# A routed-expert decoder layer on one core: the closing normalization started before the last two scatters, and two splits swapped in the expert loop

## The chip, the cores and the metric

The kernel runs on one core of a Trainium2 chip. The metric is the device time of the whole program in microseconds (us). TensorE does the matmuls (PE in the profile, PEld for its weight loads), ScalarE is ACT, VectorE is DVE, GpSimd is POOL, and SyncE (SP) issues most of the transfers. POOL issues the transfers that go by row indices.

## The reference, cut to what matters

One decoder layer for 1024 prompt tokens and 8 sample tokens of 1024 channels. The first half (gated convolution, windowed attention, output projection) gives x. The second half is a mixture of 32 experts: every token goes to two of the eight experts of one group. The result is then normalized:

```
x = x + hier_moe(rms_norm(x, norm2_g), ...)      # 32 experts, 2 per token
    # per expert: (silu(xb @ w_gate) * (xb @ w_up)) @ w_down, times the token's weight
y_prompt = rms_norm(hp, norm_f_g)
y_sample = rms_norm(hs, norm_f_g)
```

## The kernel before, in words

**Expert stage.** The weights of an expert are six chunks of 1 MB: two of the gate, two of up, two of down. SP streams all 192 chunks through twelve buffers (`e_raw`, L480); each load waits until TensorE has used the chunk that was in its buffer. Every f32 operand is split in two parts that TensorE multiplies at full rate: ACT writes the high part (`e_hi`, L1378), DVE subtracts it to get the low part (`e_lo`, L1967), and three matmuls take the place of one (L1059 to L1061 for gate and up, L1071 for down). An expert works on a list of up to 128 token rows. POOL gathers the rows of expert e+1 (L643), TensorE turns them (L1048), ACT and DVE split the turned rows (`xT_hi` L1389 and `xT_lo` L1978, both in `x_split`). The product of gate and up is formed by DVE (`activate`, L1994), turned (L1081), split again (`a_split`), and multiplied by the down weights. ACT scales the result by the token weights into `y_out` (L1408, `store_rows`), and POOL adds the rows into `summed_rows` in DRAM (L651, `scatter_rows`). A row that appears in two lists is added to twice, so each scatter waits for the one before. Empty places of a list have an index outside the table and are skipped.

The engines run independent instruction streams in the order of the code. In `step_e` the work for chunks is numbered from s, where s to s+3 are gate and up of expert e, s+4 and s+5 the down chunks of expert e-1, s+6 to s+8 the first three chunks of expert e+1. ACT's order is: `store_rows`, split s+3, s+4, silu, `a_split`, split s+5, split s+6, `x_split` of expert e+1, split s+7, s+8. DVE's order is: split s+3, s+4, `a_split`, s+5, s+6, `activate`, `x_split`, s+7, s+8. ACT's split of chunk s may start when the chunk has landed and TensorE has used chunk s-4, as `e_hi` has four places. Expert 31 keeps its output apart (`y_last`), but its down product goes to the same two PSUM banks as that of expert 30, and so TensorE waits (L1109) until ACT has stored the rows of expert 30.

**Closing pass.** After the scatter of expert 31, a branch for lists that overflow 128 rows follows (taken only if `n_ov` is above 0). Then POOL releases SP, which loads the nine row tiles of `summed_rows` into `f_out` (L535; 8 of 128 rows and one of 8). Per tile ACT squares and sums (L1481) and takes the root (L1483), DVE inverts (L2057) and scales by the norm weights (L2058), and SP stores the tile (L538, L540). `f_out` lies where `e_hi` lies, so that it can't be filled during the experts.

Of the kernel before, what the change touches and what calls it, by code (L numbers as in the profile page):

```python
# [23 lines left out]
U32 = mybir.dt.uint32  # L24
# [8 lines left out]
B8 = 8  # L33
# [73 lines left out]
def program(nc, x_prompt, x_sample, cache_conv, cache_k, cache_v, norm1_g, w_in, conv_w, w_conv_out,  # L107
# [11 lines left out]
    with ExitStack() as ctx:  # L119
# [155 lines left out]
        wcol = small("wcol", [1])  # L275
        warm = small("warm", [1])

        e_raw = [at(f"e_raw{i}", RING + 8192 * i if i < 4 else 8192 * (i - 4), [2048]) for i in range(12)]
# [18 lines left out]

        f_out = at("f_out", R5, [NT, D])
        gfb = at("gfb", RING + 8192, [D])
# [70 lines left out]
        rest_done, REST_FROM = h_hi_done, 16  # L370

        f_loaded, F_FROM = e_loaded[0:NT], 16 * 16

# [19 lines left out]
        def _(sp):  # L393
# [124 lines left out]

            sp.wait_ge(e_used, 192)
            sp.dma_start(gfb[:, :], norm_f_g.partition_broadcast(P)).then_inc(gf_loaded, 16)  # L520
            sp.wait_ge(ov_sbuf, 3)
            n_ov = sp.value_load(ov_t[0:1, 2 * OVF:2 * OVF + 1], min_val=0, max_val=OVF)
            with sp.If(n_ov > 0):
# [8 lines left out]
            sp.wait_ge(rows_written, 1)  # L532
            for n in range(NT):
                rows = P if n < 8 else B8
                sp.dma_start(f_out[0:rows, n, :], sum_rows[0:rows, n, :]).then_inc(f_loaded[n], 16)  # L535
            with sp.Fori(0, 8) as n:
                sp.wait_ge(f_done, n + 1)
                sp.dma_start(y_prompt[0, bass.ds(n * P, P), :], f_out[:, bass.ds(n, 1), :].rearrange("p a d -> p (a d)")).then_inc(f_stored, 16)  # L538
            sp.wait_ge(f_done, 9)
            sp.dma_start(y_sample[:, 0, :], f_out[0:B8, 8, :]).then_inc(f_stored, 16)  # L540
            sp.wait_ge(f_stored, 16 * NT)
            sp.wait_ge(states_out, 16 * 7)
# [3 lines left out]
        def _(pool):  # L546
# [138 lines left out]
            pool.wait_ge(ov_sbuf, 3)  # L685
            n_ov = pool.value_load(ov_t[0:1, 2 * OVF:2 * OVF + 1], min_val=0, max_val=OVF)
            for e in range(NE - 2, NE):
                scatter_rows(e)
            pool.wait_ge(scattered, 16 * NE)
            pool.sem_inc(v_free, 1)  # L690
            with pool.If(n_ov > 0):
                with pool.Fori(0, OVF) as i:
                    with pool.If(i < n_ov):
# [19 lines left out]
                        pool.sem_inc(v_free, 1)  # L713
            pool.sem_inc(rows_written, 1)


        @block.tensor
        def _(pe):
# [344 lines left out]

            def chunk_d(s, slot, c, a_hi=aT_hi, a_lo=aT_lo):
                pe.wait_ge(e_lo_done, s + 1)
                for k in range(2):
                    kk = 2 * (c % 2) + k
                    w_h, w_l = e_hi[:, slot % 4, :], e_lo[slot][:, :]
                    for a, w, st in ((a_hi, w_h, kk == 0), (a_hi, w_l, False), (a_lo, w_h, False)):
                        for x in range(2):  # L1070
                            mm = pe.matmul(bank[2 + x][:, :], a[:, kk, :], w[:, 1024 * k + 512 * x:1024 * k + 512 * x + 512],  # L1071
                                           start=st, stop=kk == 3 and a is a_lo)
# [33 lines left out]
            def down_e(e, s, slot):  # L1106
                pe.wait_ge(aT_lo_done, e + 1)
                if not isinstance(e, int) or e > 0:
                    pe.wait_ge(y_stored, e)  # L1109
                last = isinstance(e, int) and e == NE - 1  # L1110
                parts = (last_hi, last_lo) if last else (aT_hi, aT_lo)
                chunk_d(s, slot, 0, *parts)
# [47 lines left out]
        def _(act):  # L1160
# [238 lines left out]
            def store_rows(e, s_end, first=False):  # L1399
# [3 lines left out]
                if not first and not last:  # L1403
                    act.wait_ge(scattered, e * 16)
                dst = y_last if last else y_out
                act.wait_ge(wl_loaded, e * 16 + (WL_FROM + 16))
                for x in range(2):
                    ins = A.activation(dst[:, 512 * x:512 * x + 512], bank[2 + x][:, :], ACT.Copy, scale=wl[:, e:e + 1] if isinstance(e, int) else wl[:, bass.ds(e, 1)])  # L1408
                ins.then_inc(y_stored, 1)

            def step_e(e, par, s, base, uses, first=False):
# [64 lines left out]

            A.activation(warm[:, :], eps[:, :], ACT.Sqrt)
            for n in range(NT):
                rows = P if n < 8 else B8
                act.wait_ge(f_loaded[n], F_FROM + 16)  # L1480
                A.activation(f_junk[0:rows, :], f_out[0:rows, n, :], ACT.Square, accum_out=ssq[0:rows, n:n + 1]).then_inc(f_sq, 1)  # L1481
                act.wait_ge(f_sq, n + 1)
                A.activation(rms[0:rows, n:n + 1], ssq[0:rows, n:n + 1], ACT.Sqrt, bias=eps[0:rows, 0:1], scale=1.0 / D).then_inc(f_root, 1)  # L1483


        @block.vector
        def _(dve):
# [509 lines left out]
            def step_e(e, par, s, base):  # L1997
# [4 lines left out]
                sp_(5)  # L2002
                sp_(6)
                activate(e, s + 4)
                if isinstance(e, int) and e == NE - 1:
                    a_split(e)
                    sp_(7)
                    return
                x_split(e + 1, 1 - par)
                sp_(7)  # L2010
                sp_(8)
# [12 lines left out]
            step_e(31, 1, 184, 4)  # L2024


            n_ov = dve.value_load(ov_t[0:1, 2 * OVF:2 * OVF + 1], min_val=0, max_val=OVF)
            n0 = step.n
            with dve.If(n_ov > 0):
                with dve.Fori(0, OVF) as i:  # L2030
                    with dve.If(i < n_ov):
# [11 lines left out]
                        V.tensor_copy(v_aT[:, :, :], bank[6][:, :].rearrange("p (k t) -> p k t", k=4)).then_inc(v_aT_done, 1)  # L2043

            dve.wait_ge(gf_loaded, 16)

            final = Steps(dve, final_step)

            def rows_of(n):
                return P if n < 8 else B8

            def finish(n):
                r = rows_of(n)
                dve.wait_ge(f_root, n + 1)
                final.after(V.reciprocal(rms[0:r, n:n + 1], rms[0:r, n:n + 1]))  # L2057
                V.scalar_tensor_tensor(f_out[0:r, n, :], f_out[0:r, n, :], rms[0:r, n:n + 1], gfb[0:r, :], ALU.mult, ALU.mult).then_inc(f_done, 1)  # L2058


            for n in range(NT):
                finish(n)

# [26 lines left out]
```

## Time and profile before

| what | us |
|---|---|
| time of three runs: median (lowest to highest) | 1686.56 (1684.54 to 1686.68) |
| time of the profiled execution | 1685.97 |
| its span on the core | 1684.4 |
| TensorE busy | 1614.4 (96%) |
| VectorE busy | 1104.5 (66%) |
| ScalarE busy | 845.2 (50%) |
| GpSimd busy | 230.0 (14%) |

The profile tells of one execution. Its own time is 1.6 us above its span. Times within the trace are counted from the start of the span. A share of busy time is an average over the whole span; the questions of this change are about the last 100 us and about one step of the expert loop, so the views of single stretches are of more use.

### The profile page before, as it was taken

The page shows a single profiled execution, that of the slowest core. Times are in us where ns is not written, and L with a number is a line of the kernel's source. Part 1 is how long each engine was busy: PE and PEld are TensorE (multiplying, and loading weights), DVE is VectorE, ACT ScalarE, POOL GpSimd, SP SyncE. Part 2 cuts the span into 40 slices and gives each one's busy share as a digit, 9 for nine tenths or more (in the row PEclk, how much of TensorE's full clock was granted, in tenths as well). Part 3 has the DMA queues.
Part 4 walks back from the last instruction along what each step waited for, and adds up shares of the span by engine and source line. Part 5 has one row for each costly group of instructions (what it writes and reads, how often), then busy time and mean ns, then how long its engine had stood idle before and what let it go on. Part 6 is the DMA issues. An engine that isn't in the chain of part 4 may idle for free.

```text
span 1684.4 us, 26202 instructions
## 1 busy us (share of the span) xinstructions
PE 1614.4 (96%) x9427; PEld 1471.8 (87%) x9427; DVE 1104.5 (66%) x1967; ACT 845.2 (50%) x1234; POOL 230.0 (14%) x245
## 2 busy tenths in 40 slices
PE   5999999999999999999999999799999999999992
PEld 4999999999999999999999887688888888877781
DVE  5332588888887232114214576898998998888893
ACT  6011366666665321122112211678778788778773
POOL 1111011110110000000000111322122122232310
PEclk9999999999999999999999999799999999999996
DMA  5252111111112111141113712999999999999956
GB/s 150 72 135 81 55 51 51 50 48 39 50 50 88 30 39 50 50 139 50 50 50 128 290 73 82 360 389 379 371 375 377 378 375 383 367 374 367 362 217 224
DMA packets 131856, 305.30 MB, mean 181 GB/s; under 512 B 30403, under 2 KB 92079, under 8 KB 106935
## 3 DMA queue, kind: packets, MB, share of 16 engines
q1 hardware_dynamic: 115415, 267.76, 43.4%
q0 software_dynamic: 16384, 36.76, 7.5%
q8 instruction: 37, 0.61, 0.2%
q14 instruction: 20, 0.16, 0.0%
HBM read 282.81 MB, written 40.41 MB: 192 GB/s over the span
## 4 chain that ended last, share of the span: by engine, by line
PE 87%; DMA 8%; DVE 3%; issue 1%; ACT 1%; SPq 0%; DVEq 0%; ACTq 0%; POOLq 0%
PE bank L725 10%; PE bank L727 9%; PE bank L726 9%; PE bank L1071 8%; PE bank L1059 6%; PE bank L1061 6%; PE bank L1060 5%; PE bank L871 5%; PE bank L873 5%; PE bank L872 5%; DMA e_raw<-in_w_e_gate_dram 5%; PE bank L1019 2%; PE bank L1021 2%; PE bank L1023 2%; PE bank L832 2%; DMA e_raw<-in_w_e_down_dram 1%
## 5 line engine op out<-in xcount | busy, mean ns | idle before, releaser
L1967 DVE TENSOR_TENSOR e_lo<-e_raw,e_hi 128x2048 fp32r<-128x2048 f32 x192 | 433.3, 2288 | 55.6 <-ACT e_hi L1378 40.6
L1378 ACT ACTIVATE e_hi<-e_raw 128x2048 fp32r<-128x2048 f32 x192 | 364.5, 1921 | 49.0 <-DMA e_raw<-in_w_e_gate_dram 22.2
L1167 ACT ACTIVATE w_hi<-w_raw 128x1024 fp32r<-128x1024 f32 x68 | 71.6, 1055 | 323.7 <-DMA w_raw<-in_w_in_dram 179.5
L1493 DVE TENSOR_TENSOR w_lo<-w_raw,w_hi 128x1024 fp32r<-128x1024 f32 x68 | 83.2, 1224 | 201.9 <-ACT w_hi L1167 201.8
L1059 PE MATMUL bank<-e_hi,xT_hi 128*128 128x512 f32 x512 | 205.4, 401 | 3.2 <-DVE xT_lo L1978 3.2
L725 PE MATMUL bank<-h_hi,w_hi 128*128 128x344 f32 x624 | 202.9, 325 | 1.1 <-DVE h_lo L1512 1.1
L1061 PE MATMUL bank<-e_hi,xT_lo 128*128 128x512 f32 x512 | 201.8, 394 | 0.0
L1060 PE MATMUL bank<-e_lo,xT_hi 128*128 128x512 f32 x512 | 201.1, 393 | 0.0
L726 PE MATMUL bank<-h_lo,w_hi 128*128 128x344 f32 x624 | 200.1, 321 | 0.0
L727 PE MATMUL bank<-h_hi,w_lo 128*128 128x344 f32 x624 | 200.1, 321 | 0.0
L871 PE MATMUL bank<-h_hi,w_hi 128*128 128x344 f32 x576 | 190.2, 330 | 0.0
L873 PE MATMUL bank<-h_hi,w_lo 128*128 128x344 f32 x576 | 184.2, 320 | 0.0
L872 PE MATMUL bank<-h_lo,w_hi 128*128 128x344 f32 x576 | 184.1, 320 | 0.0
L725 PEld LDWEIGHTS bank<-h_hi,w_hi 128*128 128x128 f32 x624 | 118.2, 189 | 5.0 <-issue 3.5
L1059 PEld LDWEIGHTS bank<-e_hi,xT_hi 128*128 128x128 f32 x512 | 96.2, 188 | 25.8 <-issue 5.6
L727 PEld LDWEIGHTS bank<-h_hi,w_lo 128*128 128x128 f32 x624 | 118.2, 189 | 0.0
L726 PEld LDWEIGHTS bank<-h_lo,w_hi 128*128 128x128 f32 x624 | 118.0, 189 | 0.0
L1061 PEld LDWEIGHTS bank<-e_hi,xT_lo 128*128 128x128 f32 x512 | 96.2, 188 | 23.0
L1060 PEld LDWEIGHTS bank<-e_lo,xT_hi 128*128 128x128 f32 x512 | 96.1, 188 | 20.9
L872 PEld LDWEIGHTS bank<-h_lo,w_hi 128*128 128x128 f32 x576 | 108.7, 189 | 0.0
L871 PEld LDWEIGHTS bank<-h_hi,w_hi 128*128 128x128 f32 x576 | 108.5, 188 | 0.0
L873 PEld LDWEIGHTS bank<-h_hi,w_lo 128*128 128x128 f32 x576 | 108.2, 188 | 0.0
(351 smaller groups left out, 3162.5 us busy)
## 6 DMA issues: line engine op xcount, KB each, us to landing
e_raw<-in_w_e_gate_dram SPq DMA_DIRECT2D x64, 1024.0 KB
e_raw<-in_w_e_up_dram SPq DMA_DIRECT2D x64, 1024.0 KB
e_raw<-in_w_e_down_dram SPq DMA_DIRECT2D x64, 1024.0 KB
w_raw<-in_w_in_dram SPq DMA_DIRECT2D x104, 256.0 KB, 3.3
a_spill<-y_sb POOLq DMA_DIRECT2D x8, 516.0 KB, 4.1
a_raw<-a_spill SPq DMA_DIRECT2D x2, 2064.0 KB, 13.2
x_tok<-in_x_prompt_dram SPq DMA_DIRECT2D x4, 1024.0 KB, 11.1
w_raw<-in_w_attn_out_dram SPq DMA_DIRECT2D x32, 128.0 KB, 3.0
```

The lines of the kernel that those rows point to most:

```text
L725: pe.matmul(out, wh, xh, start=i == 0, stop=False)
L726: pe.matmul(out, wh, xl, start=False, stop=False)
L727: mm = pe.matmul(out, wl, xh, start=False, stop=i == len(pairs) - 1)
L871: pe.matmul(DN[c][:, 0:CH], w_hi[:, (s + 1) % 3, k, :], h_hi[:, k, cols], start=k == 0, stop=False)
L872: pe.matmul(DN[c][:, 0:CH], w_hi[:, (s + 1) % 3, k, :], h_lo[:, k, cols], start=False, stop=False)
L873: mm = pe.matmul(DN[c][:, 0:CH], w_lo[:, (s + 1) % 3, k, :], h_hi[:, k, cols], start=False, stop=k == KT - 1)
L1059: pe.matmul(out, xT_hi[:, par, kk, :], wh, start=kk == 0, stop=False)
L1060: pe.matmul(out, xT_hi[:, par, kk, :], wl, start=False, stop=False)
L1061: mm = pe.matmul(out, xT_lo[:, par, kk, :], wh, start=False, stop=kk == KT - 1)
L1071: mm = pe.matmul(bank[2 + x][:, :], a[:, kk, :], w[:, 1024 * k + 512 * x:1024 * k + 512 * x + 512], start=st, stop=kk == 3 and a is a_lo)
L1378: A.activation(e_hi[:, slot % 4, :], e_raw[slot][:, :], ACT.Copy).then_inc(e_hi_done, 1)
L1967: V.tensor_tensor(e_lo[slot][:, :], e_raw[slot][:, :], e_hi[:, slot % 4, :].bitcast(F32), ALU.subtract).then_inc(e_lo_done, 1)
```

## The change

**Expert loop.** In `step_e` the split of chunk s+6 is moved on ACT behind `x_split` of expert e+1, and on DVE behind `activate` and `x_split`. For expert 31 it is moved on DVE behind `activate` alone.

**Expert 31.** Its down product goes to banks 4 and 5, and the wait for the rows of expert 30 is dropped.

**Closing pass.** `f_out` moves to the place that `x2` had, which is free during the experts. SP waits until chunk 187 is split, the scatters of experts 0 to 29 have landed, and then loads the eight 128-row tiles. ACT loads the table of the root ahead of `store_rows(30)`, handles tiles 0 to 3, then `store_rows(31)`, then tiles 4 to 7. POOL lets the scatters of experts 30 and 31 go only after all eight tiles are loaded. When both have landed it gathers the rows of the two lists from `summed_rows` into `xg`; ACT and DVE normalize them as they did the tiles; and POOL writes them over the rows of `y_prompt` with two indirect stores, the first after the eight tile stores have landed, the second after the first. DVE works out their row numbers (`output_rows`). The tile of the 8 sample rows is loaded after the last scatter. If lists overflow, the whole pass is done again inside the branch.

```diff
+            sp.wait_ge(e_hi_done, 188)
+            sp.wait_ge(sums_begun, 16 * NT + 16)
+            sp.wait_ge(scattered, 16 * (NE - 2))
+            for n in range(8):
+                load_sums(n)
+            for n in range(8):
+                sp.wait_ge(f_done, n + 1)
+                sp.dma_start(y_prompt[0, P * n:P * n + P, :], f_out[:, n, :]).then_inc(f_stored, 16)
+            sp.wait_ge(scattered, 16 * NE)
+            load_sums(8)
...
+            for n in range(8):
+                pool.wait_ge(f_loaded[n], F_FROM + 16)
             for e in range(NE - 2, NE):
                 scatter_rows(e)
             pool.wait_ge(scattered, 16 * NE)
+            for b in range(2):
+                pool.indirect_dma_start(out=xg[:, b, :], out_offset=None, in_=sum_dram,
+                                        in_offset=bass.IndirectOffsetOnAxis(ap=gidx[:, NE - 2 + b:NE - 1 + b], axis=0),
+                                        bounds_check=ROWS - 1, oob_is_err=False).then_inc(late_gathered[b], 16)
+            pool.wait_ge(f_stored, 16 * 8)
+            for b in range(2):
+                pool.wait_ge(f_done, 9 + b)
+                if b == 1:
+                    pool.wait_ge(late_stored, LATE_STORED_FROM + 16)
+                pool.indirect_dma_start(out=y_prompt[0], out_offset=bass.IndirectOffsetOnAxis(ap=late_idx[:, b:b + 1], axis=0),
+                                        in_=xg[:, b, :], in_offset=None, bounds_check=S - 1, oob_is_err=False).then_inc(late_stored, 16)
+            pool.wait_ge(late_stored, LATE_STORED_FROM + 32)
...
             def step_e(e, par, s, base, uses, first=False):        # ACT
                 a_split(e - 1)
                 sp_(5)
-                sp_(6)
                 if isinstance(e, int) and e == NE - 1:
+                    sp_(6)
                     sp_(7)
                     return
                 x_split(e + 1, 1 - par)
+                sp_(6)
                 sp_(7)
                 sp_(8)
...
+            A.activation(warm[:, :], eps[:, :], ACT.Sqrt)
             store_rows(30, 190)
+            for n in range(4):
+                act.wait_ge(f_loaded[n], F_FROM + 16)
+                rows_root(n, n)
             store_rows(31, 192)
+            for n in range(4, 8):
+                act.wait_ge(f_loaded[n], F_FROM + 16)
+                rows_root(n, n)
+            for b in range(2):
+                act.wait_ge(late_gathered[b], LATE_FROM + 16)
+                root(xg[:, b, :], late_ss[:, b:b + 1], late_ss[:, b:b + 1], 8 + b)
+            act.wait_ge(f_loaded[8], F_FROM + 16)
+            rows_root(8, 10)
```

## Rows read from the trace of the kernel before

**Rows 1.** The page: span and part 1, busy time of an engine and its share

```profile
span 1684.4 us, 26202 instructions
PE 1614.4 (96%) x9427; PEld 1471.8 (87%) x9427; DVE 1104.5 (66%) x1967; ACT 845.2 (50%) x1234; POOL 230.0 (14%) x245
```

**Rows 2.** Busy time by window; the last two columns are DMA share and GB/s

```profile
1311.00:1347.00 36.00, 36.00 (x171) 29.61 (x170) 32.57 (x21) 28.80 (x24) 7.28 (x6) 1.00 1.00 383
...
1620.00:1632.00 12.00, 12.00 (x58) 9.96 (x57) 10.97 (x8) 10.10 (x9) 1.84 (x1) 1.00 0.31 123
...
1638.00:1639.00 1.00, 1.00 (x6) 0.78 (x6) 0.87 (x2) 0.28 (x1) 0.00 (x0) 1.00 0.06 25
1639.00:1640.00 1.00, 1.00 (x6) 0.83 (x5) 1.00 (x1) 0.56 (x1) 0.00 (x0) 1.00 0.00 0
...
1664.00:1680.00 16.00, 0.00 (x0) 0.00 (x0) 12.29 (x18) 12.11 (x27) 0.00 (x0) 0.50 1.02 404
```

**Rows 3.** Who waited for whom on PE in the expert stage: total, times, longest

```profile
PE bank L1059 <- DVE xT_lo L1978: 3.2, 5, 1.2
```

**Rows 4.** Timeline of one step of the loop: start, length, engine, line, operation

```profile
1310.71 1.03 PE L1048 MATMUL bank<-tab,xg 128*128 128x128 f32 x8
...
1311.78 1.09 ACT L1389 ACTIVATE xT_hi<-bank 128x512 fp32r<-128x512 f32 x2 [1.74 <-PE bank L1048]
...
1312.75 3.73 ACT L1378 ACTIVATE e_hi<-e_raw 128x2048 fp32r<-128x2048 f32 x2
...
1314.71 4.49 DVE L1967 TENSOR_TENSOR e_lo<-e_raw,e_hi 128x2048 fp32r<-128x2048 f32 x2 [0.20 <-ACT e_hi L1378]
...
1316.90 0.19 PEld L1059 LDWEIGHTS bank<-e_hi,xT_hi 128*128 128x128 f32 x1
```

**Rows 5.** Timeline of a late step, in which ACT waits for a chunk

```profile
1584.22 1.92 ACT L1378 ACTIVATE e_hi<-e_raw 128x2048 fp32r<-128x2048 f32 x1 [2.21 <-DMA e_raw<-in_w_e_gate_dram]
...
1588.38 1.08 DVE L1994 TENSOR_TENSOR act_sb<-sg,bank 128x512 f32<-128x512 f32 x1
1589.32 1.26 DVE L1978 TENSOR_TENSOR xT_lo<-bank,xT_hi 128x512 fp32r<-128x512 f32 x2
...
1590.71 0.50 PE L1059 MATMUL bank<-e_hi,xT_hi 128*128 128x512 f32 x1 [1.23 <-DVE xT_lo L1978]
```

**Rows 6.** Timeline of the last three scatters and what releases them

```profile
1629.84 1.84 POOL L651 DMA_INDIRECT summed_rows<-y_out,gidx  x1 [13.06 <-ACT y_out L1408]
...
1646.49 0.70 PE L1071 MATMUL bank<-e_hi,last_hi 128*128 128x512 f32 x2 [1.40 <-issue]
...
1647.20 1.58 POOL L651 DMA_INDIRECT summed_rows<-y_out,gidx  x1 [15.52 <-ACT y_out L1408]
...
1652.31 1.26 ACT L1408 ACTIVATE y_last<-bank,wl 128x512 f32<-128x512 f32 x2 [5.92 <-PE bank L1071]
...
1654.33 1.55 POOL L651 DMA_INDIRECT summed_rows<-y_last,gidx  x1 [5.55 <-ACT y_last L1408]
```

**Rows 7.** The chain of work that ended last, its last pieces: start, length, what

```profile
1654.33 6.08 DMA summed_rows<-y_last,gidx
...
1660.75 3.82 DMA f_out<-summed_rows
...
1666.38 1.28 DVE f_out L2058
...
1677.51 1.27 DVE f_out L2058
```

**Rows 8.** Timeline of the first two gathers and the load that waits for both

```profile
1063.88 1.07 POOL L643 DMA_INDIRECT xg<-normed_rows,gidx  x1 [7.12 <-DVE gidx L1926]
...
1070.53 0.34 SPq L480 DMA_DIRECT2D e_raw<-in_w_e_down_dram  x1
```

**Rows 9.** DMA issues of POOL's queue: count, KB each, median us to landing

```profile
a_spill<-y_sb POOLq DMA_DIRECT2D x8, 516.0 KB, 4.1
...
out_dram<-u_out POOLq DMA_DIRECT2D x1, 32.0 KB, 2.1
```

More of the change, by code:

```diff
@@ L529, in _ @@
                             sp.dma_start(dst[:, :, :], w[0][bass.ds(ex, 1)].rearrange("e (p k) f -> p (e k) f", p=P)).then_inc(v_loaded, 16)
[L532 to L541, printed above, removed]
+                sp.wait_ge(rows_written, 1)
+                for n in range(NT):
+                    load_sums(n)
+                for n in range(8):
+                    sp.wait_ge(f_done, n + 12)
+                    sp.dma_start(y_prompt[0, P * n:P * n + P, :], f_out[:, n, :]).then_inc(f_stored, 16)
+                sp.wait_ge(f_done, 20)
+                sp.dma_start(y_sample[:, 0, :], f_out[0:B8, 8, :]).then_inc(f_stored, 16)
+                sp.wait_ge(f_stored, 32 * NT)
             sp.wait_ge(states_out, 16 * 7)
@@ L686, in _ @@
             n_ov = pool.value_load(ov_t[0:1, 2 * OVF:2 * OVF + 1], min_val=0, max_val=OVF)
+            for n in range(8):
+                pool.wait_ge(f_loaded[n], F_FROM + 16)
             for e in range(NE - 2, NE):
@@ L1474, in _ @@
                         ins.then_inc(v_y, 1)
[L1477 to L1483, printed above, removed]
+                A.activation(warm[:, :], eps[:, :], ACT.Sqrt)
+                for n in range(NT):
+                    act.wait_ge(f_loaded[n], F_FROM + 32)
+                    rows_root(n, n + 11)
         @block.vector
@@ L2024, in _, with output_rows, scale_rows, finish @@
             step_e(31, 1, 184, 4)
+            late = Steps(dve, final_step)
+            def output_rows():
+                f, q, n, g = lst_f[:, 0:2], lst_f[:, 2:4], lst_g[:, 0:2], lst_g[:, 2:4]
+                late.after(V.tensor_copy(f, gidx[:, NE - 2:NE]))
+                late.after(V.tensor_scalar(q, f, 1.0 / NT, -4.0 / NT, ALU.mult, ALU.add))
+                late.after(V.tensor_copy(late_idx[:, :], q))
+                late.after(V.tensor_copy(q, late_idx[:, :]))
+                late.after(V.scalar_tensor_tensor(n, q, -float(NT), f, ALU.mult, ALU.add))
+                late.after(V.tensor_scalar(g, n, float(NT), 1.0, ALU.is_ge, ALU.mult))
+                late.after(V.tensor_tensor(q, q, g, ALU.add))
+                late.after(V.scalar_tensor_tensor(n, g, -float(NT), n, ALU.mult, ALU.add))
+                late.after(V.scalar_tensor_tensor(n, n, float(P), q, ALU.mult, ALU.add))
+                late.after(V.tensor_scalar(g, f, float(ROWS), float(NOROW), ALU.is_ge, ALU.mult))
+                late.after(V.tensor_tensor(n, n, g, ALU.add))
+                late.after(V.tensor_copy(late_idx[:, :], n))
+            def scale_rows(rows, root, count):
+                r = rows.shape[0]
+                dve.wait_ge(f_root, count + 1)
+                late.after(V.reciprocal(root, root))
+                V.scalar_tensor_tensor(rows, rows, root, gfb[0:r, :], ALU.mult, ALU.mult).then_inc(f_done, 1)
+            def finish(n, count):
+                r = P if n < 8 else B8
+                scale_rows(f_out[0:r, n, :], rms[0:r, n:n + 1], count)
+            output_rows()
+            dve.wait_ge(gf_loaded, 16)
+            for n in range(8):
+                finish(n, n)
+            for b in range(2):
+                scale_rows(xg[:, b, :], late_ss[:, b:b + 1], 8 + b)
+            finish(8, 10)
             n_ov = dve.value_load(ov_t[0:1, 2 * OVF:2 * OVF + 1], min_val=0, max_val=OVF)
@@ L2043, in _ @@
                         V.tensor_copy(v_aT[:, :, :], bank[6][:, :].rearrange("p (k t) -> p k t", k=4)).then_inc(v_aT_done, 1)
[L2047 to L2062, printed above, removed]
+                for n in range(NT):
+                    finish(n, n + 11)
 _INS = ["x_prompt", "x_sample", "cache_conv", "cache_k", "cache_v", "norm1_g", "w_in", "conv_w", "w_conv_out",
```

44 lines of the change are left out of this document (32 added, 12 removed).

## The prediction, made before the changed kernel ran

> **What bounds the kernel now.** I read the page first. It says that TensorE is busy 96% of a span of 1684.4 us [rows 1], which suggests that only TensorE's work matters. The views of single stretches tell it better, and they divide the end of the kernel in three.
>
> The busy time by window shows that in the expert stage the transfers are as full as TensorE: between 1311 and 1347 TensorE has no idle time and the DMA share is 1.00 at 383 GB/s [rows 2]. Between 1620 and 1632 the share is 0.31, so most of the 16 engines have run out of weights while a few still carry a backlog. That backlog ends at about 1639: the share is 0.06 up to 1639 and 0.00 after it [rows 2].
>
> The waits of TensorE over the same stage come to 3.2 us in five waits, all for `xT_lo` [rows 3]. The timeline of such a step shows why: ACT waited 2.21 us for a chunk, and `activate` and `x_split`, which stand behind that chunk on DVE, came late, until TensorE had lost 1.23 us [rows 5].
>
> After the experts the chain of waits is one of transfers: the last scatter from 1654.33 takes 6.08 us, the first tile load from 1660.75 takes 3.82 us, and then DVE's nine pieces up to 1678.8 [rows 7]. But DVE isn't the bound there. From 1664 to 1680 the DMA share is 1.02 at 404 GB/s [rows 2]: nine tiles of 0.52 MB (the last is small) are loaded and stored, 8.4 MB at 404 GB/s, 20.8 us, and this fills the time from about 1662 to the end at 1684.4. So the closing pass is bound by bytes, and TensorE's end at about 1652.3 [rows 6] is followed by 32 us of transfers.
>
> **The change part by part: the swapped splits.** In the step where TensorE never waits, the turned rows are ready at 1311.74 and ACT splits them from 1311.78 for 1.09 us. The next chunk split starts at 1312.75 and the low part of that chunk on DVE at 1314.71 [rows 4]. Today this chunk is s+7, since s+6 was split while TensorE was still at work on expert e. After the change this place is taken by s+6, which TensorE wants first. Two low parts take 4.49 us, so one ends at 1314.71 + 2.25 = 1316.96. TensorE starts on it at 1316.90 today [rows 4]. With 0.1 us from DVE's end to the weight load (1589.32 + 1.26 = 1590.58 to 1590.71 [rows 5]) the start moves to 1317.06: 0.16 us late at most, in each of some 20 steps, 3 us in all. The queue behind is ACT's s+7 and s+8 and the next `store_rows`: they shift by one split, 1.9 us, and ACT has 36.00 - 28.80 = 7.2 us idle in two experts [rows 2]. DVE has 3.4 us idle in two experts [rows 2]. It is the tight one: it now waits for the turned rows and for `e_hi` of s+6 instead of having s+6 behind it. I take this as still fitting, because `activate` moves up into the place that s+6 leaves.
>
> In the five late steps the swap returns what was lost: in rows 5 the chunk landed at 1584.22 and its low part ended about 1588.5, so TensorE could start 2.1 us before 1590.71; the five waits return at most 3.2 us [rows 3]. The two effects, +3 and -3.2, cancel within TensorE. Neither reaches the end, as follows.
>
> **Expert 31 in other banks.** TensorE's idle 1.40 us before 1646.49 goes [rows 6], and `activate` ahead of the last splits gives perhaps 0.4 us more. With up to 1.1 us of the 3.2 kept, TensorE ends at 1649 to 1650.5, not at 1652.3. What hides this gain is the new rule that the scatters of experts 30 and 31 wait for the tile loads, below. So it counts zero; without that rule it would be worth 2 to 3 us.
>
> **Closing pass.** What goes is the bound by bytes: loads and stores of 8.4 MB no longer follow the last scatter. What is late next is a chain of transfers one at a time. I add it up from the scatter of expert 29, as this is what SP waits for:
>
> - Scatter 29 is issued at 1629.84 [rows 6] and the transfers fall silent at 1639 [rows 2]: it lands at about 1638.8, 9.0 us after its issue. It waits for `y_out`, which stands on ACT behind splits of landed chunks, so I move it by nothing (at most 1 us either way). SP issues the first load at 1638.9.
> - First tile in 3.8 us [rows 7]: 1642.7. Seven more at 0.524 MB / 404 GB/s = 1.30 us [rows 2]: all loaded at 1651.8. The new loads meet no weights.
> - POOL needs 0.8 us from a signal to the transfer (1652.31 + 1.26 = 1653.57 to 1654.33 [rows 6]): scatter 30 starts at 1652.6. The price of a scatter is 6.1 us on an idle queue [rows 7] and 9.0 us beside a backlog [rows 2, 6]. Here it runs beside the tile stores. ACT does its first four tiles at 1.4 us each from about 1644.7, so stores queue from about 1648 and their 4.2 MB take 10.4 us behind the loads, until about 1662 or later. I take 9.0, since the stretch is loaded: 1661.6. (Ends: 6.1 and, as the backlog of rows 2 was on a few engines only, 12.)
> - 0.8, then scatter 31, mostly alone: 6.7 (6.1 to 9.0): 1669.1. Before the change this was 1654.33 + 6.08 = 1660.4. The gate costs 8.7 us.
> - 0.8, then the gather. The first two gathers of the stage were issued at 1063.88 and both had landed at 1070.5, with the second issued 1.4 us after the first [rows 8]: 5.2 us for one, with small list writes beside them. The lower end is the 2.1 us of a 32 KB transfer [rows 9]. I take 4.6, near the row of its own kind: 1674.5.
> - Root and scaling, from landing to finished tile: 1660.75 + 3.82 = 1664.57 to 1666.38 + 1.28 = 1667.66 [rows 7], 3.1: 1677.6. The second list is 1.4 us behind and is covered by the first one's store.
> - 0.8, then the indirect store, which no row shows. Nearest are 2.1 us for 32 KB and 4.1 us for 516 KB, plain, on the same queue [rows 9], and 6.1 us for the scatter that also adds [rows 7]. Some 65 of 128 rows are real (2064 assignments over 32 lists), so I take 3.5: 1681.9. The second store waits for the first: 0.8 + 3.5: 1686.2.
> - 0.5 us to the end (landing of scatter 31 to SP's next issue took 0.3 us [rows 7]): 1686.7.
>
> Against 1684.4 that is 2.3 us more. What lies beside this chain: the eight tiles (ACT is through at about 1657, behind `store_rows(31)` at about 1650); the table load, in ACT's wait for chunk 189; the twelve small steps of `output_rows` on DVE, before the first root; and the sample tile, whose load, root and store end about 1683.5. ACT's `store_rows(31)` stands behind four roots, and POOL waits for it; it is ready 10 us before POOL asks. SP's stores stand behind nothing but `f_done`.
>
> The Trainium skill ("DMA: Bandwidth & Descriptors", Anatomy of one DMA) gives about 2.0 us plus bytes over 436 GB/s for a transfer of POOL's queue. For 512 KB that is 3.2 us, an estimate, and the chain would end 0.6 us sooner with it for both stores. The rows disagree with it for the scatter, which takes 6.08 us alone, and there the row decides. The same page, rings and completion order) says that each engine serves its queues in turn, a whole packet at a time; the 9.0 us of scatter 29 beside weights agree with that, and it speaks against putting scatter 30 beside the stores.
>
> **Size.** The chain ends 2.3 us after the old span. Added to the profiled execution's 1685.97 this is 1688.3. That execution lies 0.6 us under the median of the runs shown, 1686.56, to which I add the same 2.3: 1688.9.
>
> **Rivals.** *The short transfers are short (faster).* If scatter 30 isn't held up by the stores (6.1), scatter 31 takes 6.1, the gather 3.5 and the stores 2.1 each, the chain loses 2.9 + 0.6 + 1.1 + 2.8 = 7.4 us and gives 1681.5. For it: those are the prices of an idle queue. Against it: the stores of eight tiles are due just then.
>
> *The indirect store is as slow as a scatter (slower).* Both scatter rows by index to DRAM. At 6.1 us each instead of 3.5, twice, one behind the other, the time is 1688.9 + 5.2 = 1694.1. It decides for "slower" from 3.5 + (3.4 - 2.3)/2 = 4.1 us per store. For it: the only indirect write of rows in the trace costs 6.08. Against it: that one also reads and adds.
>
> *The swap starves DVE.* If TensorE waits 0.3 us in each of 30 steps, 9 us, less the 3.2 returned and the 1 us of slack that `y_out` of expert 29 has, every term above moves by 4.8 us: 1693.7. For it: DVE has only 3.4 us idle in 36. Against it: the count above gives 0.16.
>
> *It doesn't do what it says.* If lists overflowed, the pass would be run twice, for some 20 us. The trace has no load of the overflow buffers, so the branch isn't taken.
>
> **How the numbers follow.** A measurement of this kernel can tell about 0.2%, 3.4 us. The forecast has 0.45: 0.37 of it within 3.4 us, 0.08 above. The short transfers have 0.20 (0.17 faster, 0.03 same). The slow store has 0.25 (0.20 slower, 0.05 same). The starved DVE has 0.10 (0.09 slower, 0.01 same). That is 0.17 faster, 0.46 same, 0.37 slower. The range goes from 1683.0, which takes in part of the short transfers, to 1695.0, which takes in the slow store. The likeliest case alone reaches from 1686 to 1692.
>
> **What would show it.** First tile load issued near 1638.9 and all landed near 1652; scatter 30 from 1652.6 and longer than 6.1 us; scatter 31 landed near 1669; indirect stores of about 3.5 us at 1678 and 1683; TensorE's end before 1651 with no effect; in the loop, waits of TensorE under 0.2 us per expert, and none for `xT_lo`. I am wrong if the loads start well before 1638, if the scatters take 6 us beside the stores, if POOL's transfers overlap, or if TensorE's last matmul moves past 1654.

## The result, and the profile after

The changed kernel takes 1689.86 us, the median of ten runs (1688.22 to 1692.04), against 1685.26 us before (ten runs, 1683.18 to 1688.38). The ratio is 1.0027, with an interval of 1.0018 to 1.0035: 4.6 us slower, between 3.0 and 5.9. The forecast was 1688.9 us and 2.3 us more than before. So the time lies inside the range, 1.0 us from the forecast, but the change cost twice what the sum gave, and just more than the 3.4 us that the prediction called "the same". The profiled execution of the changed kernel took 1692.02 us; it is one of its longest. Single executions of one kernel differ by up to 5 us here, and part of that lies ahead of the experts. TensorE turns the rows of the third list (L1048, L1082 in the changed kernel) from 1093.4 us on in one trace and from 1097.2 in another; So below kernels are compared by their ratios, and within a trace only intervals are read, some of them from this third turn of rows.

The page of the changed kernel, its span and part 1 (columns as in [rows 1]):

```profile
span 1690.5 us, 26196 instructions
PE 1615.6 (96%) x9427; PEld 1469.8 (87%) x9427; DVE 1110.9 (66%) x1983; ACT 839.1 (50%) x1240; POOL 245.9 (15%) x249
```

Against [rows 1] almost nothing has moved, except that GpSimd is busy 16 us longer (the last section shows why its scatters take more). The page can't tell where 4.6 us came from. The chain of waits can. These are its last pieces in the changed kernel (start, length, what):

```profile
1649.76 1.26 ACT y_last L1442 x2
1651.02 0.65 issue
1651.66 7.78 DMA summed_rows<-y_out,gidx
...
1660.25 6.65 DMA summed_rows<-y_last,gidx
...
1667.70 4.41 DMA xg<-summed_rows,gidx
...
1672.14 1.16 ACT f_junk L1498 x2
...
1673.64 0.17 DVE late_ss L2102
...
1673.84 1.30 DVE xg L2103
...
1676.02 4.88 DMA out_dram<-xg,late_idx
...
1681.77 0.98 POOL out_dram L721
```

The reader is to see two things. First, this is the chain of single transfers that the prediction added up, in the same order. (Before 1651.66 the view follows ACT; what really released scatter 30 is the eighth tile load. In all seven kernels with the new pass the scatter starts 1.07 us after that load has landed. `y_last` bears no such relation to it: ACT finished it 0.65 us before the scatter here, and 0.3 us or more after the scatter's start in experiments 4 and 9.) Second, the view stops at 1682.75, though the span goes on to 1690.5. What fills the rest isn't an operation of the kernel. It shows when one asks for the instructions of L119, the line to which the program's closing instructions are put down (count, shortest/median/longest in ns, first and last start):

```profile
L119 POOLq EVENT_SEMAPHORE  x2: 17/17/17, 1690.3 to 1690.4; - x2
...
L119 SPq COMPARE_BRANCH  x1: 38/38/38, 1685.2 to 1685.2; - x1
L119 POOLq DRAIN  x1: 4971/4971/4971, 1685.3 to 1685.3; - x1
```

GpSimd ends its program with a DRAIN of 4.97 us. It can't begin before the second indirect store has landed at 1684.97, because POOL waits for that, and the program ends when it is through. The same line of the kernel before:

```profile
L119 POOLq DRAIN  x1: 4644/4644/4644, 1660.8 to 1660.8; - x1
```

It took 4.64 us there too, but from 1660.8 on, after POOL's last instruction. It was over at 1665.4, with 19 us of loads and stores still to come.

The transfers of the closing pass themselves, by SP's timeline (a group of issues has its first start and the time to its last one):

```profile
1637.71 4.03 SPq L525 DMA_DIRECT2D f_out<-summed_rows  x8
...
1647.67 10.76 SPq L538 DMA_DIRECT2D out_dram<-f_out  x8
...
1666.92 0.34 SPq L525 DMA_DIRECT2D f_out<-summed_rows  x1
...
1678.61 0.28 SPq L543 DMA_DIRECT2D out_dram<-f_out  x1
```

And busy time by window, with the columns of [rows 2]:

```profile
1642.00:1650.00 8.00, 6.63 (x29) 5.06 (x27) 7.48 (x19) 7.18 (x17) 0.00 (x0) 1.00 1.03 416
1652.00:1660.00 8.00, 0.00 (x0) 0.00 (x0) 5.52 (x8) 4.34 (x11) 1.27 (x1) 0.50 1.02 352
1660.00:1668.00 8.00, 0.00 (x0) 0.00 (x0) 0.00 (x0) 0.00 (x0) 1.85 (x2) 0.50 0.36 107
```

The tile loads fill the transfer engines beside TensorE's last matmuls; scatter 30 runs while the tile stores fill them (1.02); after 1660 they carry little. So the change did what it was built for: the 8.4 MB that bounded the old end [rows 2] no longer do. What replaced them is one engine's queue of small transfers, each of which waits for the one before.

### The profile page after: what moved, and what is told of

It reads as the page before. It is cut to its first block, busy times and chain, and to the rows that moved or that the text cites. A ratio compares the mean times of both kernels' runs of the same rounds, so it can differ in the third digit from the quotient of the medians.

```text
span 1690.5 us, 26196 instructions
## 1 busy us (share of the span) xinstructions
PE 1615.6 (96%) x9427; PEld 1469.8 (87%) x9427; DVE 1110.9 (66%) x1983; ACT 839.1 (50%) x1240; POOL 245.9 (15%) x249
## 3 DMA queue, kind: packets, MB, share of 16 engines
q0 software_dynamic: 16960, 37.66, 7.6%
## 4 chain that ended last, share of the span: by engine, by line
PE 92%; DMA 3%; DVE 2%; ACT 1%; issue 1%; POOL 0%; SPq 0%; POOLq 0%; DVEq 0%; ACTq 0%
PE bank L1105 10%; PE bank L759 9%; PE bank L761 9%; PE bank L760 9%; PE bank L1093 7%; PE bank L1095 7%; PE bank L1094 7%; PE bank L905 5%; PE bank L907 5%; PE bank L906 5%; PE bank L1053 2%; PE bank L1082 2%; PE bank L1055 2%; PE bank L1057 2%; PE bank L866 2%; PE bank L857 1%
## 5 line engine op out<-in xcount | busy, mean ns | idle before, releaser
L2021 DVE TENSOR_TENSOR e_lo<-e_raw,e_hi 128x2048 fp32r<-128x2048 f32 x192 | 428.7, 2285 | 16.1 <-ACT e_hi L1412 16.0
L1412 ACT ACTIVATE e_hi<-e_raw 128x2048 fp32r<-128x2048 f32 x192 | 358.6, 1919 | 3.9 <-DMA e_raw<-in_w_e_down_dram 2.4
```

The source lines that it names most:

```text
L1412: A.activation(e_hi[:, slot % 4, :], e_raw[slot][:, :], ACT.Copy).then_inc(e_hi_done, 1)
L2021: V.tensor_tensor(e_lo[slot][:, :], e_raw[slot][:, :], e_hi[:, slot % 4, :].bitcast(F32), ALU.subtract).then_inc(e_lo_done, 1)
```

## The experiments

Every experiment was timed against the kernel before. What is said "against the changed kernel" is worked out from the two ratios.

### 1. Only the swapped splits

The kernel before, with this alone:

```diff
             sp_(5)                          # ACT; on DVE the same, with activate ahead
-            sp_(6)
             x_split(e + 1, 1 - par)
+            sp_(6)
             sp_(7)
```

> The kernel before with the swapped splits alone. Theory: in the trace of the changed kernel TensorE waits about 0.1 us per expert for the low part of chunk s+6, where it had none, but loses none of the 3.2 us for xT_lo, and its last turn of rows starts 1.7 us earlier than before. In the kernel before the end hangs on TensorE's end, so all of this should reach the end, with 0.3 us from activate ahead of the last splits: 1.5 to 2.0 us less than before (about -0.1%). Rival: the weights' last landing sets the end of the stage and nothing is gained (0). Rival of my prediction: DVE starves, and it is 3 us or more slower.

Measured: 1683.08 us, 0.9985 (0.9976 to 0.9994), 2.6 us faster (1.0 to 4.0), where 1.5 to 2.0 was expected. TensorE's waits in the expert stage:

```profile
PEld bank L1059 <- DVE e_lo L1968: 6.4, 28, 0.3
...
PEld bank L1059 <- DVE xT_lo L1979: 0.2, 1, 0.2
```

The 3.2 us in five waits for `xT_lo` [rows 3] are gone. In their place come 28 waits of the weight loads of 0.23 us, one in nearly each step. By the sums of this view alone the swap would cost TensorE 3.4 us; the time says that it gains. The two are told apart by the distance between the turn of the first list and that of the last (matmuls of one line: count, shortest/median/longest, first and last start). First the kernel before:

```profile
L1048 PE MATMUL bank<-tab,xg x256: 270/273/421, 1068.7 to 1621.2; 128*128 128x128 f32 x128
```

and then with the swap alone:

```profile
L1048 PE MATMUL bank<-tab,xg x256: 270/273/421, 1067.0 to 1616.8; 128*128 128x128 f32 x128
```

That is 552.5 and 549.8 us for the same 31 steps: 2.7 us less within the loop. Some 0.3 of it lies in the first two steps, whose length differs by up to 1.2 us among the twelve traces; the rest is the swap's.

### 2 and 3. Only the other banks, and both

The kernel before, with expert 31's product in banks 4 and 5 and without TensorE's wait; and the same with the swap.

```diff
-                if not isinstance(e, int) or e > 0:
+                if not last and (not isinstance(e, int) or e > 0):
                     pe.wait_ge(y_stored, e)
-                parts = (last_hi, last_lo) if last else (aT_hi, aT_lo)
+                parts = (last_hi, last_lo, 4) if last else (aT_hi, aT_lo)
...
-                dst = y_last if last else y_out
+                dst, b0 = (y_last, 4) if last else (y_out, 2)
```

> The kernel before with expert 31's down product in banks 4 and 5, alone. Theory: the wait of 1.40 us before TensorE's last down product goes and nothing takes its place, so the last scatter and all behind it come 1.4 us earlier. Rival: the low part of the last chunk, ready on DVE only at 1645.9, takes its place, and the gain is 0.5 us or none.

Measured: 1684.78 us, 0.9996 (0.9987 to 1.0005). That is 0.7 us less, and can't be told from nothing; 1.4 was expected. The scatter ahead is what the expectation left out:

```profile
1645.08 5.95 DMA summed_rows<-y_out,gidx
1651.14 0.70 issue
1651.84 5.88 DMA summed_rows<-y_last,gidx
```

Scatter 31 now waits for scatter 30, which lands 0.81 us ahead of its start, and not for TensorE. With the same 5.95 and 0.81 us after 1647.20 in [rows 6], it could have started at 1653.96 in the kernel before, an estimate, and it did start at 1654.33: the most that the banks alone could bring was 0.4 us.

> The kernel before with both of these and the old closing pass. Theory: the two add up, TensorE ends about 3.5 us earlier (as it does in the changed kernel) and the old closing pass follows it: 3.3 us less than before, 0.2% under it and about 8 us under the changed kernel. Rival: the gains overlap, and it is 2 us or less.

Measured: 1682.62 us, 0.9980 (0.9971 to 0.9989), 3.4 us faster than before and 0.47% under the changed kernel. This beats both: it is the change without its closing pass. The chain of its end:

```profile
1646.14 6.18 DMA summed_rows<-y_out,gidx
...
1653.12 6.41 DMA summed_rows<-y_last,gidx
...
1659.87 3.83 DMA f_out<-summed_rows
```

The last scatter starts 1.2 us earlier than in [rows 7], though the third turn of rows came 1.6 us later in this execution, and the old pass follows behind it.

### 4. Only the closing pass (with the other banks)

The changed kernel with `sp_(6)` back in its old place on both engines.

```diff
                 sp_(5)
+                sp_(6)
...
                 x_split(e + 1, 1 - par)
-                sp_(6)
                 sp_(7)
```

> The changed kernel with the old order of splits in the loop; new closing pass and banks kept. Theory: the closing pass hangs on the landing of expert 29's scatter, which was at 1637.6 in the changed kernel and at 1638.8 before; the swap is worth 1.1 us there, so this is 1 us above the changed kernel and 5.5 us above the kernel before. Rival: the landing of that scatter is set by the backlog of weights and not by the splits, and it equals the changed kernel within 0.3 us.

Measured: 1692.81 us, 1.0041 (1.0027 to 1.0054): 2.4 us above the changed kernel, where 1 was expected, but the two intervals overlap. In the trace the first tile load starts 542.6 us after the third turn of rows, against 541.4 to 542.0 in the six kernels that have the swap and the new pass: the 1 us of the expectation is there, and the rest of the 2.4 isn't shown. The closing pass with the banks costs about 7 us (4.5 to 9.1) without the swap, and the swap makes up for a part of it.

### 5. The kernel before, with GpSimd's end delayed

This is the test of the theory that GpSimd's last instruction costs 4.6 us wherever it isn't covered. Nothing is moved but the point at which POOL may end:

```diff
             pool.sem_inc(rows_written, 1)
+            pool.wait_ge(f_stored, 16 * NT)
```

> The kernel before, in which GpSimd at its end also waits until all nine tiles are stored. It moves no data in that time. Theory: GpSimd's closing DRAIN takes 4.6 to 5.0 us whenever it starts (4.64 before, from 1660.8, beside the closing pass; 4.97 after, from 1685.3, with nothing beside it). Then this kernel is 4.6 to 5.0 us slower than before, and the DRAIN starts at about 1684.1. Rival: the DRAIN waits for something that a recent indirect transfer leaves behind; here the last one is 23 us old, so the DRAIN is short (under 0.5 us) and the time is that of before.

Measured: 1689.98 us, 1.0032 (1.0020 to 1.0044), 5.2 us slower (3.4 to 7.4).

```profile
L119 POOLq DRAIN  x1: 4644/4644/4644, 1681.0 to 1681.0; - x1
```

This is the plainest result of the study. The work of the kernel is that of before, GpSimd's last indirect transfer had landed 24 us before the DRAIN began, and still the program is longer by about one DRAIN. A rival held that the DRAIN was long only because a transfer had just been made; it falls.

### 6. The changed kernel, with GpSimd's end moved forward

POOL doesn't wait for its own last store (SP still does):

```diff
-            pool.wait_ge(late_stored, LATE_STORED_FROM + 32)
-            pool.sem_inc(v_free, 1)
             with pool.If(n_ov > 0):
+                pool.wait_ge(late_stored, LATE_STORED_FROM + 32)
+                pool.sem_inc(v_free, 1)
```

> The changed kernel, in which GpSimd doesn't wait for its own second indirect store unless lists overflow (SyncE still does). Theory: the DRAIN is of fixed length and starts at about 1682.8 instead of 1685.3, the end comes 2.4 us earlier, about 1687.4. Rival: the DRAIN ends about 5 us after the last transfer of GpSimd has landed, whenever it begins: no change against the changed kernel, and the DRAIN is 7.4 us long.

Measured: 1688.81 us, 1.0022 (1.0013 to 1.0031), some 0.8 us under the changed kernel, with intervals that overlap. The last store lands at 1683.57, and:

```profile
L119 POOLq DRAIN  x1: 7588/7588/7588, 1680.3 to 1680.3; - x1
```

That is 2.6 us longer than in the changed kernel: it begins as soon as POOL has issued the store, and ends at 1680.3 + 7.6 = 1687.9, 4.3 us after the landing. The expected 2.4 us weren't there: the DRAIN waits for transfers that are still out and then takes most of its time again. A wait in the program can be dropped, but this one can't be passed.

### 7. The changed kernel, with the tile stores behind the scatters

SP issues the eight tile stores only after scatter 31, to take them away from scatter 30.

```diff
+            sp.wait_ge(scattered, 16 * NE)
+            load_sums(8)
             for n in range(8):
                 sp.wait_ge(f_done, n + 1)
                 sp.dma_start(y_prompt[0, P * n:P * n + P, :], f_out[:, n, :]).then_inc(f_stored, 16)
-            sp.wait_ge(scattered, 16 * NE)
-            load_sums(8)
```

> The changed kernel with the eight tile stores held back until the last scatter has landed. Theory: the scatter of expert 30 took 7.8 us instead of 6.1 and that of expert 31 6.65 because the stores ran beside them; both fall to about 6.1, scatter 31 lands 2.3 us earlier; the stores then take 10.4 us from there, to about 1675.5, and slow the two gathers by 1 to 2 us; the first late store is then held by neither. In sum 0 to 1.5 us less than the changed kernel. Rival: the scatter is slower for another reason than the stores, and its length stays at 7.8; then the time is 1 to 3 us more.

Measured: 1694.33 us, 1.0057 (1.0044 to 1.0071), about 5 us above the changed kernel, a miss in the time. GpSimd's timeline shows a hit and the miss:

```profile
1651.67 1.59 POOL L671 DMA_INDIRECT summed_rows<-y_out,gidx  x1 [20.75 <-ACT y_last L1442]
1658.31 1.55 POOL L671 DMA_INDIRECT summed_rows<-y_last,gidx  x1 [5.04 <-DMA summed_rows<-y_out,gidx]
1665.23 1.07 POOL L713 DMA_INDIRECT xg<-summed_rows,gidx  x1 [5.37 <-DMA summed_rows<-y_last,gidx]
...
1680.76 1.01 POOL L721 DMA_INDIRECT out_dram<-xg,late_idx  x1 [13.11 <-DMA out_dram<-f_out]
1684.86 0.99 POOL L721 DMA_INDIRECT out_dram<-xg,late_idx  x1 [3.08 <-DMA out_dram<-xg,late_idx]
```

Scatter 30 took 5.8 us instead of 7.8, so the stores do cost it 2 us. But the indirect stores must come after the tile stores whose rows they mend, and so POOL waited 13.11 us for `f_out` to be stored. The expectation had left out that wait. On an idle queue each indirect store took 3.2 us to land.

### 8. The second indirect store set free

It writes to a buffer of its own and doesn't wait for the first.

```diff
-                if b == 1:
-                    pool.wait_ge(late_stored, LATE_STORED_FROM + 16)
-                pool.indirect_dma_start(out=y_prompt[0], out_offset=...
+                pool.indirect_dma_start(out=y_prompt[0] if b == 0 else aside, out_offset=...
```

> The changed kernel, in which the second indirect store writes its rows to a buffer of its own in DRAM instead of to y_prompt, and so doesn't wait for the first. The rows of expert 31's list in y_prompt are then not repaired. Theory: the one-at-a-time rule costs what the second store stands behind the first: it would start at about 1678.4 instead of 1681.8 and the end comes 3.3 us earlier, about 1686.5. Rival: two stores at once share the queue's work and the second takes that much longer: under 1 us of gain.

Measured: 1687.49 us, 1.0020 (1.0011 to 1.0029), about 1.2 us under the changed kernel instead of 3.3, with intervals that overlap.

```profile
1672.46 1.01 POOL L720 DMA_INDIRECT out_dram<-xg,late_idx  x1 [5.74 <-DVE xg L2102]
1674.53 1.44 POOL L720 DMA_INDIRECT aside<-xg,late_idx  x1 [1.05 <-DVE xg L2102]
```

With the wait gone, the second store is held by its own rows: DVE has them scaled 2.1 us after the first list's. It then took 4.2 us, beside the first. The two overlap for 1.45 us of the 3.2 that were expected.

### 9. The changed kernel with the old banks

The product of expert 31 goes to banks 2 and 3 again, and TensorE waits for `y_stored` again: the diff of experiment 2, taken back.

> The changed kernel with expert 31's down product back in the banks of expert 30, with its wait. Theory: the scatter of expert 30 waits for the tile loads and not for y_last, so TensorE may end 1.4 us later and nothing moves: within 0.3 us of the changed kernel, 0.27% above the kernel before. Rival: y_last is late for ACT's tiles 4 to 7 and with them for the tile stores, and 1 to 1.4 us reach the end.

Measured: 1688.93 us, 1.0028 (1.0016 to 1.0039), the ratio of the changed kernel. A wait of TensorE is put back, and the time doesn't notice.

### 10. The changed kernel without the two indirect stores

```diff
-            pool.wait_ge(f_stored, 16 * 8)
-            for b in range(2):
-                pool.wait_ge(f_done, 9 + b)
...
-            pool.wait_ge(late_stored, LATE_STORED_FROM + 32)
```

> The changed kernel without the two indirect stores into y_prompt and the waits for them: the rows of the last two lists are gathered and normalized but not written. It prices them. Theory: GpSimd's DRAIN then starts at about 1670 and is over by 1675 beside the rest; the end is the landing of the sample rows' store, 1681.1 in the changed kernel, plus 0.4: 9 us less than the changed kernel and 4.4 us less than the kernel before (0.26% under it). Rival: the DRAIN isn't of fixed length and stays on the path, and it is 5 us less or fewer than the changed kernel.

Measured: 1680.85 us, 0.9978 (0.9968 to 0.9988), 3.5 us faster than before and 8.2 us under the changed kernel. Here too GpSimd's end was looked at:

```profile
L119 POOLq DRAIN  x1: 10072/10072/10072, 1666.7 to 1666.7; - x1
```

It began with two gathers still out, was the longest of all, and ended at 1676.8, ahead of the span's end at 1679.3. So it cost nothing. The two stores and the DRAIN behind them are worth these 8.2 us. But the kernel is no faster than experiment 3, which has the old closing pass (0.9978 against 0.9980), though it leaves the rows of two lists unwritten. So what it gains over the kernel before is the gain of the swap and the banks, and nothing of the early pass is left over that these intervals can show. The single traces lean its way (from the third turn of rows to the end 584.4 us here, 586.6 in experiment 3), but the gate on the scatters takes most of what the pass saves: counted in the same way, scatter 31 lands at 570.3 us here and at 562.4 in experiment 3.

## Why the prediction was right, and where it was off

**The sum, term by term.** Forecast, and what the changed kernel's trace shows:

| term | forecast | measured |
|---|---|---|
| first tile load issued | 1638.9 | 1637.7 |
| from there to scatter 30's start | 13.7 | 14.0 |
| scatter 30 | 9.0 | 7.8 |
| reaction, scatter 31 | 7.5 | 7.5 |
| reaction, gather | 5.4 | 5.2 |
| root and scaling | 3.1 | 3.0 |
| reaction, first indirect store | 4.3 | 5.8 |
| reaction, second indirect store | 4.3 | 4.1 |
| from its landing to the end | 0.5 | 5.5 |
| end of the span | 1686.7 | 1690.5 |

**The end: the step that failed.** "0.5 us to the end" was worked out from SP, which reacts to a landing in 0.3 us [rows 7]. But SP isn't the engine that ends last when POOL's own transfer is the last one. The DRAIN of 4.64 us stood in the trace of before, hidden, and the prediction didn't look there. For TensorE's earlier end the prediction did name what hides it. The same question put to POOL's end would have found the DRAIN under the old pass, which ran on for 19 us behind it. Experiment 5 shows this cost by itself, 5.2 us, and in experiment 6 starting it early gained 0.8 us, with intervals that overlap, and not 2.4.

**Scatter 30 beside the stores: right mechanism, price 1.2 us too high.** The prediction argued that transfers beside it would hold it up, and the runs bear that out: 7.8 us beside the stores in the changed kernel (7.1 to 8.1 in the six kernels that have them there), 5.8 without them in experiment 7. Nine came from scatter 29, whose backlog was of weights.

**The first indirect store: 3.5 forecast, 4.9 measured.** The second took 3.2, and so did both in each of experiments 4, 7 and 9. The first differs in one thing, told in the last section, and needn't do so in every execution. The Trainium skill's form ("DMA: Bandwidth & Descriptors", Anatomy of one DMA), 2.0 us plus the bytes over 436 GB/s, gives 3.2 us for the 512 KB of all 128 rows, an estimate. That agrees in the number, but not all these bytes move: GpSimd's queue carries 37.66 MB in the changed kernel and 37.22 in experiment 10, 0.22 MB for one store. For these the form gives 2.5 us, an estimate too, and the trace has 3.2. The rival of the slow store (6.1) is out: no indirect store took over 4.9 us.

**The swap: the cost was right, the return too small.** The starts of the turns, step by step, give the period of an expert. Before, it is 17.93 us on average wherever TensorE has no wait, and in the eight late steps from 1472 to 1620 it is 18.5: 148.3 us for 8, 4.8 us over 8 x 17.93. In the changed kernel it is 18.03 on average, in the late steps too. So the swap costs 0.10 us in each of 29 steps, 2.9 us where 0.16 in some 20 steps, 3, was forecast, and it returns 4.8 us where "at most 3.2" was. The bound of 3.2 was read from the waits of TensorE's matmuls alone [rows 3]. The waits of its weight loads were left out, which the view of before puts down to "issue". They are in the main the same standstills, seen one instruction earlier and longer (1.65 us where [rows 5] has 1.23):

```profile
PEld bank L1059 <- issue: 5.6, 6, 1.6
```

The waits in the changed kernel:

```profile
DVE xT_lo L2032 <- ACT xT_hi L1423: 26.0, 31, 1.3
DVE act_sb L2048 <- PE bank L1095: 11.7, 29, 0.5
...
PEld bank L1093 <- DVE e_lo L2021: 6.2, 28, 0.3
```

The first row is what the swap asks of DVE: it waits 26.0 us for `xT_hi` where it waited 1.7 before, as it has nothing to do behind `activate`. The third is all that reaches TensorE, so the starved DVE falls as a rival. The net is 1.9 us in the loop by these sums. The other traces bear it out: from the third turn of rows to the last it is 524.0 to 524.9 us in the four kernels with the old order and 522.5 to 523.0 in the eight with the new one. The 2.6 and 2.4 us of experiments 1 and 4 agree with it within their intervals.

**The loads.** They began 1.2 us early. The prediction moved scatter 29 by nothing, "at most 1 us either way"; here it was issued at 1628.3, 1.5 us before that in [rows 6]. Counted from the third turn of rows it starts at 532.0 to 532.5 us in the eight kernels with the swap and at 533.5 to 534.3 in the four without, and of that its own length takes a part back (9.3 us to landing in the changed kernel, 8.9 in experiment 4). So a gain of the loop does reach the end, where the prediction had said that neither effect of the swap would: it had them cancel. By these counts the swap is worth some 1 us there, and the loads' 1.2 are in the main its own.

**TensorE's end hidden.** It ends at 1648.6, just ahead of the 1649 to 1650.5 of the forecast, and experiment 9, which puts the wait back, shows that its 1.4 us are worth nothing here. The 2 to 3 us that it "would be worth without that rule" go with the 3.4 of experiment 3, in which swap and banks meet the old pass; but most of that is the swap, since the banks alone gave 0.7, and that not surely. By experiment 2 the term was too high even without the gate: scatter 31 would have waited for scatter 30.

**The other rivals.** The short transfers (1681.5) needed 6.1 for scatter 30 and 2.1 for the stores; the runs gave 7.8 and 3.2 to 4.9. The overflow branch wasn't taken.

**Why the point was near all the same.** By single spans the errors are -1.2 for the loads, -1.2 for scatter 30, +1.4 for the first store, +5.0 for the end, and -0.2 for the rest: +3.8. The forecast of 1688.9 lies 1.0 us from the measured median, but the profiled execution is 2.2 us above its own median, and the runs of before have a median 1.3 us lower in ten than in three. The first store has a part in that: it took 4.9 us in this execution, 1.6 more than the 3.2 of three other kernels. So the total came near by luck in part: the loads and scatter 30 were forecast 2.4 us too long, which paid for half of the missing 5.0. The cleaner measure is the difference: 2.3 forecast, 4.6 measured.

## What to carry to other kernels

Ask of every engine what it does after its last instruction, and what covers that; an end that costs nothing under a long pass costs its full length once that engine becomes the last, so look first whether the last transfer of a program has to be GpSimd's. Work taken off a bound of bytes and turned into a chain of dependent transfers costs 4 to 9 us a link here, with the reaction: count the links before the bytes. And when a change holds several parts, time them apart: here a gain of 3.4 us stood hidden under a loss of 8, and the last experiment shows that even without its late stores the new pass is no faster than the old one.

## What the runs showed of the hardware that I had not expected

**GpSimd's closing DRAIN has a price of its own.** It took 4.64 us in the kernel before and in experiments 1, 2, 3 and 5, and 4.97 in the changed kernel and in experiments 4, 7, 8 and 9. With transfers out it is longer, 7.59 and 10.07 us, and ends 4.3 us after the last of them lands. The other engines' end about when their own last work does. In the kernel before, TensorE's took 3.22 us, up to 1652.3, where its last matmul ends, VectorE's 1.31 us, up to 1678.8, where its last scaling ends, and those of ScalarE and SyncE 0.32 and 0.01 us. GpSimd's took its 4.64 us in experiment 5 with nothing of its own left to wait for. What it does in that time no run shows.

**A two-input operation on VectorE makes GpSimd's issue longer.** The scatters, shortest/median/longest in ns, first of the kernel before and then of the changed one:

```profile
L651 POOL DMA_INDIRECT summed_rows<-y_out,gidx x31: 1576/1597/2600, 1104.3 to 1647.2; - x31
```

```profile
L671 POOL DMA_INDIRECT summed_rows<-y_out,gidx x31: 1607/2637/2651, 1105.3 to 1651.7; - x31
```

The instruction is the same and takes 1.0 us more in most steps. It comes with the swap: the median is 2.64 us in experiments 1 and 9, which have it, and 1.60 in experiment 4, which hasn't. What the swap changes is what DVE does when the scatter starts. In the step of [rows 4] DVE's low parts end at 1319.2 and go on at 1320.76, and the scatter, at 1319.72 for 1.59 us, starts in the gap. In the changed kernel there is no gap; DVE's timeline of that step:

```profile
1318.42 8.89 DVE L2021 TENSOR_TENSOR e_lo<-e_raw,e_hi 128x2048 fp32r<-128x2048 f32 x4
```

and GpSimd's:

```profile
1321.72 2.64 POOL L671 DMA_INDIRECT summed_rows<-y_out,gidx  x1 [5.35 <-ACT y_out L1442]
```

The second of the four low parts ends at about 1322.9, 1.1 us after the scatter's start, and 1.1 + 1.6 is about what the issue takes. It isn't the swap as such: ten scatters of the kernel before, most of them late, start under a low part too, hence its longest of 2.60 us. In all twelve traces 285 scatters start while a two-input operation of DVE runs. All but one of them end 1.45 to 1.51 us after that operation does, whether they take 1.6 us or 2.7. The 99 that start without one take 1.55 to 1.60 us. The first indirect store shows the same:

```profile
1675.88 1.28 DVE L2103 SCALAR_TENSOR_TENSOR xg<-xg,late_ss,gfb 128x1024 f32<-128x1024 f32 x1
1676.02 2.04 POOL L721 DMA_INDIRECT out_dram<-xg,late_idx  x1 [5.90 <-DVE xg L2103]
```

DVE got in 0.14 us ahead, and POOL took 2.04 us instead of the 1.0 of the second store and of experiments 4, 7 and 9; DVE ends at 1677.16, and 0.90 us later POOL does, nearly a full issue. The store landed 4.88 us after its start, not 3.2, of which the issue explains 1.0. Experiment 6 has it again: DVE at 1674.69, the store at 1674.98 for 1.89 us, its end 0.90 us after DVE's, and so has the second store of experiment 8 (1.44 us, 0.87 after DVE's end). Two places don't fit, and in both DVE had started no more than 0.1 us ahead: the first store of experiment 8 (DVE at 1672.37, POOL at 1672.46 for 1.01 us) and scatter 30 of experiment 4 (DVE at 1651.77, POOL at 1651.86 for 1.57 us). There POOL took no longer, and it was DVE that took 1.35 us for its 1.28. The Trainium skill ("SBUF — State Buffer", SBUF: two separate sides) has a rule for this: GpSimd and VectorE share a pair of ports by an exclusive lock; whoever starts first keeps it for its whole instruction, and the other one waits. An operation of VectorE with two inputs from SBUF takes part in that only against a GpSimd operation that reads SBUF. The traces agree in all but these two places, with some 1.0 us per issue in the loop. That the length hangs on what DVE does at that moment is shown; that it is this lock is argued. In the loop the longer issue costs nothing, as nothing waits for a scatter there but the next one.
